# Fewer, wider and rounded small matrix products in a two-block transformer kernel, and another order around the first cross keys

### Which function is being tuned?

```python
# gated linear attention, first block: gates of rank 16
log_alpha = log_sigmoid(glr @ gla_w_gate_up + gla_b_gate) / 16
# even mixer: differential attention, 4 heads, causal, ALiBi
p = softmax(q1 @ k1.T * scale + bias) - lam * softmax(q2 @ k2.T * scale + bias)
o = p @ v
# odd mixer: stick-breaking attention, 16 heads
z = q @ k.T * scale
log_1m = where(strict, log_sigmoid(-z), 0)
tail = cumsum(log_1m, reverse=True) - log_1m
o = where(strict, exp(log_sigmoid(z) + tail), 0) @ v
# cross attention, each layer, 4 heads of 256: normed queries and keys
k = rmsnorm((mem_n @ w_kv)[keys], k_gain); q = rmsnorm(h @ w_q, q_gain)
```

### Which lines change?

Four parts. The differential outputs are made once for a head, with the key block on the outside and products over all later queries, and `ev_pt` keeps the turned blocks of a whole head in one buffer. In the unit of key blocks 3 and 2, both masks are added in one product per head, and the sums within the own block are one product over the whole unit. The gates are a rounded product over 48 stacked rows (rank 16, three parts) in place of a float32 product over 16. In the cross attention the first keys are kept inside the norm, ahead of its last squares, and their squares are added by VectorE, cut in two parts and summed with rounded products.

```diff
@@ diff_out
-                if b == 0 and h >= 1:
+                if b < NB - 1:
+                    return
+                if h >= 1:
                     pe.wait_ge(tile_ready, TILES_DIFF + h)
-                for a in range(b + 1):
-                    mm = mm_(ps[:, 1, b * P:(b + 1) * P], ev_v[:, a, h * P:(h + 1) * P],
-                             ev_pt[:, it % 2, a * P:(a + 1) * P], start=(a == 0), stop=(a == b))
-                mm.then_inc(pv_ready, 1)
+                for a in range(NB):
+                    at = a * (NB - 1) * P
+                    mm = mm_(ps[:, 1, a * P:SEQ], ev_v[:, a, h * P:(h + 1) * P], ev_pt[:, at + a * P:at + SEQ],
+                             start=(a == 0), stop=(a == NB - 1), skip_group_check=True)
+                mm.then_inc(pv_ready, NB)
...
+            def copy_turned_blocks(it, h, b):
+
+                act.wait_ge(pt_ready, it + 1)
+                if b == 0 and h >= 1:
+                    act.wait_ge(pv_ready, it)
+                n_ = (NB - 1) * P
+                at = P if b == NB - 1 else 0
+                blocks = ev_pt[:, at:at + NB * n_].rearrange("p (a n) -> p a n", n=n_)
+                f_(blocks[:, 0:b + 1, b * P - at:(b + 1) * P - at],
+                   ps[:, 0, 0:(b + 1) * P].rearrange("p (a n) -> p a n", n=P), ACT.Copy).then_inc(pt_copied, 1)
@@ stick_scores, stick_exponent
-                    for j in range(2):
-                        mm = mm_(ps[:, b + j, at:at + P], ident_r[:], od_later[:, 2, :], start=False, stop=True,
-                                 skip_group_check=True)
+                w = len(UNITS[u]) * P
+                for j in range(2):
+                    mm = mm_(ps[:, b + j, 0:w], ident_r[:], spread(od_later[:, 2, :], len(UNITS[u])), start=False,
+                             stop=True, skip_group_check=True)
...
                 for j in range(2):
+                    _, hi, lo = unit_parts(t, u)
+                    for part in (hi, lo):
+                        mm_(ps[:, unit_bank(u) + j, 0:UNIT_COLUMNS[u]], od_later[:, 0, :], part[:, j, :],
+                            start=False, stop=True, skip_group_check=True)
                     for kb in UNITS[u]:
                         z = block_at(kb)[1]
-                        for b in range(kb, NB):
+                        for b in range(kb + 1, NB):
...
-                                mm = mm_(ps[:, unit_bank(u) + j, a0:a0 + w], od_later[:, 0 if b == kb else 1, :],
+                                mm = mm_(ps[:, unit_bank(u) + j, a0:a0 + w], od_later[:, 1, :],
@@ turn_ranks, gates (TensorE)
-                pe.wait_ge(aux["gup"], 16)
-                pe.wait_ge(glr_kept, 1)
+                pe.wait_ge(gup_cut, 1)
+                pe.wait_ge(glr_cut, 1)
                 for t in range(2):
-                    mm = mm_(ps[:, 5 + t, :], m1_gup[:, t, :], sums[0:RANK, :], start=True, stop=True)
+                    mm = mm_(ps[:, 5 + t, :], gup_parts[:, t, :], rank_parts[:], start=True, stop=True)
@@ the stacked parts (VectorE; ScalarE rounds gup_parts and rank_parts)
-            v.tensor_tensor(m1_glr[:], acc_rows(c + 3)[:, :, P:P + RANK], rs_rows(NB, RANK), ALU.mult
-                            ).then_inc(glr_ready, 1)
+            dve.wait_ge(gup_rounded, 1)
+            v.tensor_tensor(gup_parts[0:RANK], m1_gup[0:RANK], gup_parts[0:RANK].bitcast(FP32), ALU.subtract
+                            ).then_inc(gup_cut, 1)
+            done(gup_cut)
+            for a in range(3):
+                ins = v.tensor_tensor(m1_glr[:, :, a, :], acc_rows(c + 3)[:, :, P:P + RANK], rs_rows(NB, RANK),
+                                      ALU.mult)
+            ins.then_inc(glr_ready, 1)
...
+            dve.wait_ge(glr_rounded, 1)
+            lows = slice(2 * RANK, 3 * RANK)
+            v.tensor_tensor(rank_parts[lows, :], ps[lows, 6, :], rank_parts[lows, :].bitcast(FP32), ALU.subtract
+                            ).then_inc(glr_cut, 1)
@@ cross: TensorE
-                        sum_squares(2, ones, MEM, query_bank(n["job"]))
+                        sum_cut(ones_r, key_parts(), query_bank(n["job"]), 2, MEM)
@@ norm_x: VectorE
-                if first_low is not None:
-                    low(first_low)
+                if ahead is not None:
+                    ahead()
                 for k in range(KT - 2, KT):
                     add_squares(k)
                 cut_sums()
@@ cross: VectorE
-                if layer == 0:
-                    use_rs_x()
-                keep_keys(0)
+                def first_keys():
+                    if layer == 0:
+                        use_rs_x()
+                    keep_keys(0)
+                    low(at + 2)
+
+                update_and_norm(of, f"x{layer}", ahead=first_keys)
                 keep_values(0)
                 low(at + 3)
                 use_rs_x()
                 low(at + 4)
+                at_sq = SQUARES_BEFORE_CROSS[layer]
+                a, b = sq[:, at_sq % 2, 0:MEM], sq[:, 1 - at_sq % 2, 0:MEM]
+                dve.wait_ge(sq_ready, at_sq + 2)
+                v.tensor_tensor(a, a, b, ALU.add).then_inc(v_step, 1)
+                done(v_step)
+                cut_squares(a, key_parts())
                 low(at + 5)
```

More of the change, by code:

```diff
@@ L178, in build @@
             m1_gq = sb("m1_gq", [P, 2, SEQ], FP32, s)
+            with ExitStack() as t:
+                gup_parts = sb("gup_parts", [3 * RANK, 2, P], FP32R, t)
+                rank_parts = sb("rank_parts", [3 * RANK, SEQ], FP32R, t)
+                m1_glr = sb("m1_glr", [P, NB, 3, RANK], FP32, t)
             m1_gk = sb("m1_gk", [P, 2, SEQ], FP32, s)
@@ L254, in build @@
             with ExitStack() as t:
-                m1_gup = sb("m1_gup", [16, 2, P], FP32, t)
+                m1_gup = sb("m1_gup", [3 * RANK, 2, P], FP32, t)
                 m1_k = sb("m1_k", [P, SEQ], FP32, t)
@@ L261, in build @@
                 m1_c = sb("m1_c", [P, M1C], FP32, t)
-                m1_glr = sb("m1_glr", [P, NB, RANK], FP32, t)
             with ExitStack() as t:
@@ L270, in build @@
         with ExitStack() as s:
-            ev_c = sb("ev_c", [P, 2, SEQ], FP32, s)
+            ev_c = sb("ev_c", [P, SEQ], FP32, s)
             with ExitStack() as t:
@@ L276, in build @@
             ev_s = sb("ev_s", [P, 3, 2, SEQ], FP32, s)
-            ev_pt = sb("ev_pt", [P, 2, SEQ], FP32, s)
+            ev_pt = sb("ev_pt", [P, NB * (NB - 1) * P + P], FP32, s)
             ev_bias = sb("ev_bias", [P, 4, SEQ], FP32R, s)
@@ L345, in build @@
         glr_turned = sem("glr_turned")
-        glr_kept = sem("glr_kept")
+        gup_rounded = sem("gup_rounded")
+        gup_cut = sem("gup_cut")
+        glr_rounded = sem("glr_rounded")
+        glr_cut = sem("glr_cut")
         gate_ready = sem("gate_ready")
@@ L449, in mix_parts, with key_parts @@
             return mix_hi[:, i % 2, :], mix_lo[:, i % 2, :]
+        def key_parts():
+            return query_hi[:, 1, 0:MEM], query_lo[:, 1, 0:MEM]
         def query_parts(h):
@@ L627, in sum_squares, with sum_cut @@
                 n["job"] += 1
-            def sum_cut(mat, parts, bank, count=1):
+            def sum_cut(mat, parts, bank, count=1, cols=SEQ):
                 n["cut"] += 1
@@ L635, in sum_cut @@
                 for i, part in enumerate(parts):
-                    mm = mm_(ps[:, bank, :], mat, part, start=(i == 0), stop=(i == 1))
+                    mm = mm_(ps[:, bank, 0:cols], mat, part, start=(i == 0), stop=(i == 1))
                 mm.then_inc(sq_summed, count)
@@ L834, in turn_ranks @@
                 for b in range(NB):
-                    mm = nc.tensor.transpose(ps[0:RANK, 6, b * P:(b + 1) * P], m1_glr[:, b, :], ident)
+                    mm = nc.tensor.transpose(ps[0:3 * RANK, 6, b * P:(b + 1) * P],
+                                             m1_glr[:, b, :, :].rearrange("p a n -> p (a n)"), ident)
                 mm.then_inc(glr_turned, 1)
             def gates():
-                pe.wait_ge(aux["gup"], 16)
-                pe.wait_ge(glr_kept, 1)
+                pe.wait_ge(gup_cut, 1)
+                pe.wait_ge(glr_cut, 1)
                 for t in range(2):
-                    mm = mm_(ps[:, 5 + t, :], m1_gup[:, t, :], sums[0:RANK, :], start=True, stop=True)
+                    mm = mm_(ps[:, 5 + t, :], gup_parts[:, t, :], rank_parts[:], start=True, stop=True)
                 mm.then_inc(gate_ready, 1)
@@ L1564, in _ @@
             f_(m1_band[:], m1_c[:, 2 * SEQ:M1C], ACT.Copy).then_inc(band_ready, 1)
+            act.wait_ge(aux["gup"], 16)
+            f_(gup_parts[:], m1_gup[:], ACT.Copy).then_inc(gup_rounded, 1)
             square_made(m1_k[:], c + 2)
@@ L1568, in _ @@
             act.wait_ge(glr_turned, 1)
-            f_(sums[0:RANK, :], ps[0:RANK, 6, :], ACT.Copy).then_inc(glr_kept, 1)
+            f_(rank_parts[:], ps[0:3 * RANK, 6, :], ACT.Copy).then_inc(glr_rounded, 1)
             high(c + 7)
@@ L1729, in _ @@
                       lambda it, i: exponentials(it, ev_s, (DIFF_ITEMS[i][1] + 1) * P),
```

(35 more changed lines are left out.)

### What does the profiler show before the change?

One profiled execution on the slowest core, in us unless ns is written; L12 is line 12 of the kernel. 1 busy time (PEld: TensorE's weight loads), 2 busy tenths in 40 slices (PEclk: granted clock), 3 DMA queues, 4 the chain that ended last, 5 costly groups with the idle time before them and its releaser, 6 DMA issues.

```text
span 2577.6 us, 32141 instructions
## 1 busy us (share of the span) xinstructions
PE 2551.4 (99%) x12640; PEld 2116.9 (82%) x12640; DVE 1591.9 (62%) x1964; ACT 911.3 (35%) x1183; POOL 10.1 (0%) x24
## 2 busy tenths in 40 slices
PE   8999999999999999999999999999999999999999
PEld 6888888778888888878898888888886888888887
DVE  6444468866444468687665747485357665775745
ACT  4222234553222245344443323233146343432322
POOL 0000001000000000000000000000000000000000
PEclk9999999999999999999999999999999999999999
DMA  4222233112222232212322222223210232232222
GB/s 168 101 95 98 98 109 120 66 50 92 105 89 100 96 115 100 98 59 106 115 99 70 95 98 98 98 94 122 98 50 6 94 115 82 83 106 91 98 98 82
DMA packets 37235, 241.90 MB, mean 94 GB/s; under 512 B 4400, under 2 KB 7232, under 8 KB 8960
## 3 DMA queue, kind: packets, MB, share of 16 engines
q1 hardware_dynamic: 35008, 234.12, 26.1%
q10 hardware_dynamic: 1472, 4.85, 0.6%
q0 software_dynamic: 640, 1.31, 0.2%
HBM read 236.86 MB, written 2.10 MB: 93 GB/s over the span
## 4 chain that ended last, share of the span: by engine, by line
PE 92%; DVE 5%; ACT 1%; issue 1%; DMA 0%; SPq 0%; DVEq 0%; ACTq 0%
PE ps L591 23%; PE ps L593 23%; PE ps L592 23%; PE ps L1261 2%; PE ps L609 1%; PE ps L611 1%; PE ps L610 1%; PE ps L1208 1%; PE ps L745 1%; PE ps L747 1%; PE ps L746 1%; PE ps L1242 1%; PE ps L795 1%; DVE op_lo L1878 1%; DVE sums L1892 1%
## 5 line engine op out<-in xcount | busy, mean ns | idle before, releaser
L591 PE MATMUL ps<-op_hi,w_hi 128*128 128x512 f32 x2056 | 802.6, 390 | 13.7 <-DVE op_lo L1878 9.6
L593 PE MATMUL ps<-op_hi,w_lo 128*128 128x512 f32 x2056 | 801.2, 390 | 0.0
L592 PE MATMUL ps<-op_lo,w_hi 128*128 128x512 f32 x2056 | 801.1, 390 | 0.0
L1320 ACT ACTIVATE w_hi<-w_raw 128x2048 fp32r<-128x2048 f32 x217 | 414.2, 1910 | 488.3 <-PE ps L593 310.2
L1997 DVE TENSOR_TENSOR w_lo<-w_raw,w_hi 128x2048 fp32r<-128x2048 f32 x217 | 496.9, 2292 | 45.1 <-ACT w_hi L1320 30.0
L591 PEld LDWEIGHTS ps<-op_hi,w_hi 128*128 128x128 f32 x2056 | 386.5, 188 | 96.5 <-issue 14.8
L593 PEld LDWEIGHTS ps<-op_hi,w_lo 128*128 128x128 f32 x2056 | 386.4, 188 | 80.5
L592 PEld LDWEIGHTS ps<-op_lo,w_hi 128*128 128x128 f32 x2056 | 386.6, 188 | 80.3
L1962 DVE SCALAR_TENSOR_TENSOR x<-ps,x 128x512 f32<-128x512 f32 x134 | 92.7, 692 | 310.7 <-PE ps L593 293.0
L591 PE MATMUL ps<-h_hi,w_hi 128*128 128x512 f32 x692 | 269.6, 390 | 0.0
L592 PE MATMUL ps<-h_lo,w_hi 128*128 128x512 f32 x692 | 269.4, 389 | 0.0
(11 more groups left out here) (359 smaller groups left out, 3111.8 us busy)
## 6 DMA issues: line engine op xcount, KB each, us to landing
w_raw<-in_wstream_dram SPq DMA_DIRECT2D x217, 1024.0 KB, 4.9
w_raw<-in_wstream_dram SPq DMA_DIRECT2D x8, 256.0 KB, 7.3
x<-in_x_dram SPq DMA_DIRECT2D x4, 512.0 KB, 7.2
cr_m<-in_mem_dram ACTq DMA_DIRECT2D x2, 1024.0 KB, 4.8
out_dram<-x SPq DMA_DIRECT2D x3, 512.0 KB, 2.6
m_s<-m_q POOLq DMA_DIRECT2D x16, 64.0 KB, 2.6
ev_s<-in_alibi_dram ACTq DMA_DIRECT2D x1, 1024.0 KB, 4.8
m_c<-in_rope_dram ACTq DMA_DIRECT2D x1, 640.0 KB, 4.0
```

The costliest lines, as they stand in the source:

```text
L591: mm_(o, w_hi[:, c % 4, w], hi[:, k, 0:cols], start=(k == 0), stop=False)
L592: mm_(o, w_hi[:, c % 4, w], lo[:, k, 0:cols], start=False, stop=False)
L593: mm = mm_(o, w_lo[:, c % 4, w], hi[:, k, 0:cols], start=False, stop=(k == kt - 1))
L1320: f_(w_hi[:, c % 4, :], w_raw[:, c % 2, :], ACT.Copy).then_inc(w_hi_ready, 1)
```

### What were the times without the change?

| | before |
|---|---|
| median of three runs | 2580.53 us |
| the profiled execution | 2579.67 us, span 2577.6 us |
| granted TensorE clock, mean | 0.999 |
| TensorE busy | 2551.4 us (99%), 12640 matmul records |
| VectorE busy | 1591.9 us (62%) |
| ScalarE busy | 911.3 us (35%) |
| chain that ended last | PE 92%, DVE 5%, ACT 1%, issue 1% |

### What did the forecast say?

TensorE, busy 99% of the span, was taken to bound the kernel. Savings of 2.4, 2.4, 1.4, 3.2 and 1.2 us sum to 10.6 us; less about 0.6 us for reappearing waits, this gave 2570.5 us, range 2567.0 to 2576.0.

### Did it help?

Run time stayed within half a per cent, down by 0.40%.

| | before | after |
|---|---|---|
| median, six runs each | 2579.85 us (2577.39 to 2581.89) | 2569.34 us (2568.73 to 2570.39) |
| ratio, 95% interval | 1 | 0.9960 (0.9947 to 0.9973) |
| the profiled execution | 2579.67 us, span 2577.6 us | 2568.96 us, span 2567.1 us |
| TensorE busy | 2551.4 us, 12640 records | 2542.1 us, 12538 records |
| VectorE busy | 1591.9 us | 1594.7 us |

The account below looks back on a forecast made before the run.

Parts of the forecast that it names:

- Adding the masks of two key blocks in one product: Stick-breaking, unit of two key blocks: one mask pair dropped, the other widened, about 0.3 us net per head pair, 2.4 us.
- One sum product over the whole unit: Stick-breaking sums: four fewer products per head pair at 0.074 us each beyond their columns, 0.3 us, 2.4 us over eight.
- Most of the time freed in stick-breaking stays: Stick-breaking: inputs of the sums lie ready somewhat before TensorE reaches them, so most of the saving was expected to stay.
- The wait ahead of the first query slab: Cross attention: TensorE's 1.61 us wait should go in both layers once VectorE keeps the first keys earlier, 3.2 us.
- The feared cost: Cross attention, slower case: VectorE's earlier wait for the keys holds up the norm by 2.6 us in both layers.
- The sum of key squares as rounded products: Cross attention: the sum falls from 0.86 us to about 0.25 us, 1.2 us over two layers.
- Rounded gates: Gates: four float32 records of 1.91 us become two rounded products of 0.5 us, 1.4 us saved.
- Differential outputs once for a head: Differential attention: wider products cover the same columns, 2,560 per head, so no gain was counted.
- The cost that the forecast did name: Differential attention, slower case: the single buffer of turned probabilities makes three heads wait 2.2 us each for their outputs.
- 0.6 us off for waits that reappear: Whole kernel: about 0.6 us taken off the summed saving of 10.6 us for waits that reappear.

### Why the time came out near the forecast, with two of its steps wrong

The forecast was 2570.5 us from five terms, 10.0 us below the 2580.53 us then known; 2569.34 us were measured, 10.5 us below the 2579.85 us of six runs. The main cause of the gain was forecast: TensorE is busy 99% of the span, and fewer small products in stick-breaking and a wait taken away at the start of both cross attentions shorten its stream. Undoing the stick-breaking part alone (a mask product and a sum product for every key block again) cost 4.7 us, 5.25 us between traces alike in the clock. Keeping the first cross keys only after the norm again cost 2.7 us, 3.7 us by the two stretches of the trace that it concerns. That the total came so near is in part luck: two steps failed and lost about 2.4 us together, and larger gains elsewhere made up for them, with 0.84 us at the start that the change does not explain.

- **Adding the masks of two key blocks in one product, 0.3 us per head pair, 2.4 us forecast.** Right in mechanism, too small: from the first score product to the first sums the unit of two key blocks went from 1.70 to 1.20 us, 4.0 us over eight pairs. The forecast priced the mask products alone, and they did get 0.30 us shorter (0.65 to 0.35 us); the float32 score products beside them also got 0.20 us shorter (1.05 to 0.85 us) once nothing of another kind came between.
- **One sum product over the whole unit, 0.29 us per pair, 2.4 us forecast.** Too large: the unit's sums took 1.41 us before (1914.04 to 1915.45) and 1.20 us after (1922.50 to 1923.70), 1.7 us over eight. The price per product, 0.074 us, came from two pieces of the chain, 16 products in 2.54 us and 24 in 3.13 us over the same columns. The first of them follows float32 products, whose modelled end hides 0.1 us: from start to start, 16 such products take 2.64 us (1918.87 to 1921.51) and 24 take 3.13 us (1914.04 to 1917.17), 0.061 us per product, and by that price the term would have been 2.0 us.
- **Most of the time freed in stick-breaking stays.** Right. A pair went from 12.42 to 11.64 us, 6.2 us over eight, and no new wait appeared in the steady pairs; the stage as a whole gained 5.5 us. At its two ends TensorE waits for VectorE's inputs of the first and the last sums, 2.9 us in place of 2.4 us, so about 0.5 us came back there. The three errors in stick-breaking cancel in part: 4.8 us forecast, 5.5 us measured.
- **The wait ahead of the first query slab, 1.61 us in each layer, 3.2 us forecast.** Right, and 0.16 us per layer too small: the wait as shown starts at the modelled end of the record ahead, while the starts lay 1.77 us further apart. The feared cost, VectorE standing 2.6 us in the norm for the keys, did not come: in the changed kernel it kept them at 1234.63 us, right behind the work before it.
- **The sum of key squares as rounded products, 1.2 us over two layers.** Right: 0.67 us per layer remain when the wait is put back. The sum itself went from 0.68 to 0.24 us from start to start, not from 0.86 us, and the slab product behind it from 0.42 to 0.23 us.
- **Rounded gates, 1.4 us.** The step failed. It counted TensorE's time, which did fall from 1.91 to 0.66 us, and not VectorE, which got 1.35 us of extra work (0.41 for the gate weights, 0.26 for two more copies, 0.68 for the ranks) in a stretch where it was already nearly full: 9.62, 9.54 and 9.22 us busy of each 10 us from 410 to 440 us in the kernel before. TensorE then waited 1.1 us ahead of the third scores of the sliding window, which need the bank of the first. With the old gates the stage took 103.90 us, with the new ones 103.82 us, and with the new ones less one cut of 0.7 us on VectorE 102.69 us. The Trainium skill, in "FP8 and Floating Point Precision" under "TensorE Precision Notes", says that true float32 makes four passes through the array. The trace agrees in direction, 1.91 us against 0.66 us for the same 1,024 columns. TensorE's time was not what ended the stage.
- **Differential outputs once for a head, nothing counted.** The step failed. The columns are indeed the same, and TensorE's time for them fell by 0.3 us only over the four heads. But the small products had filled the time until VectorE emptied the next slab's bank; put off to the end of the head, they left TensorE waiting at two slab boundaries and were then still to be done: 1.26 us. With the outputs by items again the stage was back at 105.27 us from 106.51 us. The cost that the forecast did name, three heads that wait for the single buffer of turned blocks, fell on ScalarE (5.0 us in three waits), and TensorE shows no wait for it.
- **0.6 us off for waits that reappear.** Too little: the gates' wait and the differential outputs come to about 2.4 us. What made up for it were stick-breaking and the cross waits, each larger than forecast, and 0.84 us at the start, where the first input landed in 4.87 us in place of 5.75 us. No run isolates that last piece; it is not explained by anything that the change does there. In the traces of the five kernels with a part undone or left out, the same input took 4.67 to 5.22 us.

### What carries over to other kernels?

Where one engine is full, price a change of small products by starts in the timeline of that engine, with the neighbours that they interrupt, and look at the engine that has to prepare their operands: here 1.25 us saved on TensorE were lost to 1.35 us of preparation on VectorE. Small products that stand between an accumulation and the reuse of its bank may cost nothing where they are; here, moved together, they left waits behind and still had to be paid, 1.26 us in all. The wait that the profile showed on the full engine, 1.61 us, was worth 1.85 us in each layer, as the engine that releases it had room to do that work earlier.

### What did the runs show of the hardware?

- After the same kind of wait, 1.6 to 1.9 us long, the granted clock of TensorE was down to about half (1.2 of 2.4 GHz) in some executions and not in others: 0.50 over 3 us in the kernel before, 0.54 in the changed one, 1.00 with stick-breaking undone. It is worth 1.2 to 1.4 us here (157.42 us against 156.27 us from the start of the odd mixer to the first pair's outputs with the new stick-breaking, 158.31 against 156.92 us with the old), as much as the smaller parts of the change, so stretches were compared only between traces alike in this. The Trainium skill, "TensorE: Matmul & The Clock Gate", "What's actually happening", says of the warming up that the number of products which run at the lower rate varies from run to run of one kernel. The traces show the like after this wait, but between kernels that differ a little; of one kernel only the mean granted clock of each execution is on record, 0.998 to 1.000 over ten executions with stick-breaking undone.
- VectorE took 0.68 us for 16 partitions by 512 columns (the cut of the ranks) and 0.69 us for 128 partitions by 512 (a product in the rotation of the keys): few partitions saved nothing.
- Four float32 score products took 0.85 us behind one another, and 1.05 us in two halves with two rounded products between them.
